# The first eight slices of activations and weights, issued on two queues in turn

## The chip, the cores and the metric

One Trainium2 chip, all eight cores, one program on each. The metric is the device time of the slowest core in microseconds. Each core works on one block of 128 tokens (and on the block before it, which its window needs), with all the weights, so every core reads the whole of the weights from HBM by itself. No core waits for another.

## The reference

One layer with a sequence of 1024 tokens and a width of 1024, all in f32:

```
x = x + 0.5 * swiglu_ffn(rms_norm(x, ffn1_norm[l]), ffn1_w_gu[l], ffn1_w_down[l])
h = rms_norm(x, mix_norm[l])
q, k, v, c_pre, b_post, u, g_attn, g_conv = split_cols(h @ w_in[l], IN_WIDTHS)
...
x = x + merged @ w_out[l]
x = x + memory_cross_attention(rms_norm(x, xattn_norm[l]), rms_norm(mem, mem_norm[l]), ...)
x = x + 0.5 * swiglu_ffn(rms_norm(x, ffn2_norm[l]), ffn2_w_gu[l], ffn2_w_down[l])
return rms_norm(x, final_norm)
```

Only the beginning matters here: the first line, and of it the product of the normed x with the first columns of `ffn1_w_gu`, whose inner width is 2816.

## The kernel before

The weights come as one stream of blocks of 128 x 1024 f32 (512 KB), in the order in which TensorE uses them. Products are made in three passes for accuracy: ScalarE makes the high part of a block (L834), VectorE the rest (L1112), and TensorE multiplies high by high, high by low and low by high (L452 to L454).

The first four blocks are cut finer, so that work can start early. They lie in HBM as eight slices, one for each group kt of 128 channels of x. A slice holds x transposed for that group (128 x 256, both token tiles) and half a weight block (128 x 512), 384 KB together; its tile is called `begin`. ScalarE takes slice after slice: it scales and rounds the part of x (L843, to hT) and rounds the part of the weights (L875, to wsp), VectorE makes the low parts (L1124, L1163), and TensorE multiplies. Ahead of that ScalarE needs the constants (`held`, gains among them), which it fetches itself (L867).

SyncE issues the stream, in this order: the eight slices (L357), the whole blocks 4 to 7 (L348, tile `raw`, eight buffers), the activations x by tokens (L362, tile `xs`, 1024 KB), and then blocks 8 to 11; from there on each block waits until a buffer is free. SyncE's queue and ScalarE's are two hardware queues (q1 and q10 in the profile), GpSimd's a third; all are served by the core's 16 DMA engines.

The first two chunks of 256 columns of the first feed-forward need four blocks each: chunk 0 the eight slices, chunk 1 the whole blocks 4 to 7. The norm is applied afterwards: ScalarE squares xs (L879), takes the root (L883), converts block 8 (L834), loads another function table and makes the SiLU of chunk 0 with 1/rms as its scale (L898); VectorE multiplies by the other half (L1273). TensorE turns the result of chunk 0 with four transposes (L519) after it has done the products of chunk 1. These transposes are the first work of TensorE that depends on xs.

TensorE runs 15 small products on a matrix of ones (L607) until the first slice is there.

Of the kernel before, what the change touches and what calls it, by code (L numbers as in the profile page):

```python
# [14 lines left out]
P = 128  # L15
D, S, F, M = 1024, 1024, 2816, 256
HALF = 512
DT, MT = D // P, M // P
# [69 lines left out]
SLICE = 2 * P + HALF  # L88
# [35 lines left out]
def hs(h):  # L124
    return slice(h * HALF, (h + 1) * HALF)
# [6 lines left out]
def build(nc, x, mem, memT, weights, consts, places, final_gain, out):  # L132
    with ExitStack() as ctx:
# [3 lines left out]
        def sem(name):  # L137
            return ctx.enter_context(nc.semaphore(name))

        def overlay(*groups):  # L140

            size = lambda g: sum(int(np.prod(s[1:])) * (2 if d == BF16 else 4) for _, s, d in g)
            found, biggest = [], max(groups, key=size)
            for g in groups:
                if g is not biggest:
                    with ExitStack() as inner:
                        found += [inner.enter_context(nc.sbuf_tensor(*t)) for t in g]
            found += [ctx.enter_context(nc.sbuf_tensor(*t)) for t in biggest]
            byname = {t.name: t for t in found}
            return [byname[n] for g in groups for n, _, _ in g]  # L150
# [52 lines left out]
        first_in = [sem(f"first_in{kt}") for kt in range(DT)]  # L203
# [57 lines left out]
        first = begin[:, :].rearrange("p (k n) -> p k n", k=DT)  # L261
# [22 lines left out]
        def laid(n, count):  # L284

            at = DT * P * SLICE + (n - HALVED) * P * BLOCK
            return weights[at:at + count * P * BLOCK].rearrange("(a p n) -> p a n", a=count, p=P)

        def lows(n):
            return low_made, n + 1  # L290

# [50 lines left out]
        @block.sync  # L342
        def _(sp):
            def fetch(k):

                if k >= RAW:
                    sp.wait_ge(*lows(RING[k - RAW]))
                sp.dma_start(raw[:, k % RAW:k % RAW + 1, :], laid(RING[k], 1)).then_inc(raw_in[k % RAW], 16)  # L348

            def fetch_ahead(k):  # L350
                sp.wait_ge(block_done, END[("mk", 5)])
                n = 2 * AHEAD_PAIRS[k]
                sp.dma_start(ahead[:, 2 * k:2 * k + 2, :], laid(n, 2)
                             ).then_inc(ahead_in[k], 16)

            for kt in range(DT):
                sp.dma_start(first[:, kt, :], weights[kt * P * SLICE:(kt + 1) * P * SLICE].rearrange("(p n) -> p n", p=P)  # L357
                             ).then_inc(first_in[kt], 16)
            for k, n in enumerate(RING):
                fetch(k)  # L360
                if n == RAW - 1:
                    sp.dma_start(xs[:, :, :], x).then_inc(x_in, 16)  # L362
                if n in AHEAD_AT:
                    fetch_ahead(AHEAD_AT.index(n))
            sp.wait_ge(scaled_out[0], 1)
            sp.dma_start(out[:, hs(0)], result[:, hs(0)]).then_inc(out_done, 16)
            sp.wait_ge(out_done, 32)
# [81 lines left out]
        def _(pe):  # L449
# [12 lines left out]
            def rows(step, blocks, outs, tokens, source, norm=None, in_the_middle=None):  # L462

                for b in blocks:
                    n = FIRST[step] + b
                    if n >= HALVED:
                        pe.wait_ge(*lows(n))
                    for k in range(2):
                        kt = 2 * b + k
                        if n < HALVED:  # L470
                            pe.wait_ge(*((half_low, n + 1), lows(n))[k])
                        if norm is not None:
                            pe.wait_ge(h_low, channel(norm, kt))
                        for o, cols in zip(outs, tokens):
                            ins = three(o, both(source, kt, cols), parts(n, k * HALF, (k + 1) * HALF),
                                        kt == 0, kt == DT - 1)
                        if k == 0 and in_the_middle:
                            in_the_middle()
                    ins.then_inc(block_done, 1)
# [340 lines left out]
        def _(e):  # L820
# [44 lines left out]
                e.activation(kmT[:, j, :], bank[MK_BANK[j]][:, 0:M], ACT.Copy).then_inc(mk_made, 1)  # L865

            e.dma_start(held[:, :], consts).then_inc(const_in, 16)  # L867
            e.wait_ge(made_consts, 2)
            e.activation(junk[:, 0:1], ones[:, 0:1], ACT.Copy)
            e.wait_ge(const_in, 16)  # L870
            for kt in range(2 * HALVED):
                n, k = divmod(kt, 2)
# [708 lines left out]
```

## Time and profile before

| | before |
|---|---|
| median of 3 runs | 501.26 us (501.12 to 501.39) |
| profiled execution, its own time | 501.26 us |
| span of the slowest core (core 3) | 499.7 us |
| spans of the eight cores | 498.5 to 499.7 us |
| TensorE busy | 98% of the span |
| VectorE, ScalarE busy | 77%, 66% |
| DMA, mean over the span | 252 GB/s |

The time of an execution is the span, from the first to the last instruction of the slowest core, and what lies around it. Busy times of TensorE are modelled for the ends of pipelined products, so the 98% does not say that it runs at its peak. The views read are the chain of waits, the timeline of single engines, the list of waits, the spans of the cores, the list of DMA issues with the time from issue to landing, and the table of busy times by stretches. All rows are of core 3, the slowest, where nothing else is said.

### The profile page before, as it was taken

Reading aid. Unit: us, or ns where it says so; the run is one execution under the profiler, and the core shown is the slowest. Engines: PE = TensorE matmul, PEld = TensorE weight load, DVE = VectorE, ACT = ScalarE, POOL = GpSimd, SP = SyncE. Lnnn points to the kernel's source line nnn. Section 1 sums busy time; section 2 is a strip of 40 time slices with the busy share of each in tenths; the row PEclk is TensorE's granted clock in tenths of the full one; section 3 lists DMA queues with packets and bytes.
Section 4 is the critical chain, followed back from the end, with each engine's and each line's share of the span. In section 5 each row is a group of like instructions: output and inputs, shape, how many; then the busy total and the mean of one; then the engine's idle time right before and its main releaser. Section 6 shows DMA issues by size and latency. Waiting matters only on the chain.

```text
span 499.7 us, 8359 instructions; the slowest of 8 cores (498.5 to 499.7 us)
## 1 busy us (share of the span) xinstructions
PE 487.7 (98%) x2528; PEld 413.3 (83%) x2528; DVE 384.7 (77%) x496; ACT 329.3 (66%) x469; POOL 39.9 (8%) x72
## 2 busy tenths in 40 slices
PE   7999999999999999999999999999999999999994
PEld 6778888888888888988999888889788878888883
DVE  4779675876978587658988987986934979999794
ACT  5585444447535444579787888768864889888682
POOL 1003210111010000101121001200000100000001
PEclk9999999999999999999999999999999999999998
DMA  7997996745865766549977698999999999998961
GB/s 228 327 340 224 295 320 230 247 129 179 223 177 190 206 194 210 162 133 296 297 225 238 216 277 242 267 330 331 290 328 339 338 321 322 288 282 249 326 202 43
DMA packets 34875, 125.67 MB, mean 252 GB/s; under 512 B 4176, under 2 KB 4304, under 8 KB 34448
## 3 DMA queue, kind: packets, MB, share of 16 engines
q1 hardware_dynamic: 31632, 114.57, 72.3%
q0 software_dynamic: 2912, 10.23, 7.7%
q8 instruction: 22, 0.36, 0.3%
q10 hardware_dynamic: 288, 0.34, 0.2%
q14 instruction: 21, 0.17, 0.2%
HBM read 124.53 MB, written 0.59 MB: 250 GB/s over the span
## 4 chain that ended last, share of the span: by engine, by line
PE 88%; DMA 4%; DVE 2%; issue 2%; SPq 2%; ACT 1%; DVEq 0%; ACTq 0%
PE bank L452 25%; PE bank L454 25%; PE bank L453 24%; PE bank L494 4%; DMA raw<-in_weights 4%; PE bank L495 2%; PE bank L519 1%; PE bank L676 1%; DVE wsp L1112 1%; PE bank L556 1%; SPq L357 1%; SPq L348 1%; PE bank L780 1%; PE bank L662 1%; PE bank L574 1%
## 5 line engine op out<-in xcount | busy, mean ns | idle before, releaser
L834 ACT ACTIVATE wsp<-raw 128x1024 fp32r<-128x1024 f32 x204 | 212.3, 1059 | 96.2 <-PE bank L454 78.1
L1112 DVE TENSOR_TENSOR wsp<-raw,wsp 128x1024 fp32r<-128x1024 f32 x204 | 241.4, 1226 | 14.4 <-ACT wsp L834 13.3
L452 PE MATMUL bank<-wsp,hT 128*128 128x512 f32 x376 | 149.2, 397 | 2.6 <-DVE wsp L1163 1.4
L454 PE MATMUL bank<-wsp,hT 128*128 128x512 f32 x376 | 146.8, 390 | 0.0
L453 PE MATMUL bank<-wsp,hT 128*128 128x512 f32 x376 | 146.5, 390 | 0.0
L452 PEld LDWEIGHTS bank<-wsp,hT 128*128 128x128 f32 x376 | 70.6, 188 | 20.6 <-issue 6.9
L454 PEld LDWEIGHTS bank<-wsp,hT 128*128 128x128 f32 x376 | 70.6, 188 | 15.1
L453 PEld LDWEIGHTS bank<-wsp,hT 128*128 128x128 f32 x376 | 70.7, 188 | 13.6
L452 PE MATMUL bank<-wsp,actT 128*128 128x512 f32 x132 | 53.0, 402 | 0.0
L454 PE MATMUL bank<-wsp,actT 128*128 128x512 f32 x132 | 51.6, 391 | 0.0
L453 PE MATMUL bank<-wsp,actT 128*128 128x512 f32 x132 | 51.5, 390 | 0.0
L1273 DVE SCALAR_TENSOR_TENSOR act<-bank,rstd,sil 128x256 f32<-128x256 f32 x33 | 15.0, 481 | 20.9 <-ACT sil L898 20.5
L494 PE MATMUL bank<-hT,wsp 128*128 128x260 f32 x128 | 30.7, 335 | 0.0
L454 PEld LDWEIGHTS bank<-wsp,actT 128*128 128x128 f32 x132 | 24.8, 188 | 5.4
L495 PE MATMUL bank<-hT,wsp 128*128 128x130 f32 x128 | 28.7, 224 | 0.0
L452 PEld LDWEIGHTS bank<-wsp,actT 128*128 128x128 f32 x132 | 24.8, 188 | 4.6
L453 PEld LDWEIGHTS bank<-wsp,actT 128*128 128x128 f32 x132 | 24.9, 188 | 4.5
L495 PEld LDWEIGHTS bank<-hT,wsp 128*128 128x128 f32 x128 | 24.5, 192 | 0.1
L494 PEld LDWEIGHTS bank<-hT,wsp 128*128 128x128 f32 x128 | 24.1, 188 | 0.1
L898 ACT ACTIVATE sil<-bank,rstd 128x256 f32<-128x256 f32 x33 | 14.4, 470 | 14.9 <-PE bank L454 14.8
L374 POOL DMA_DIRECT2D rep<-rel_dram x32 | 15.8, 499 | 82.7 <-DVE hot L1225 78.2
L1225 DVE SCALAR_TENSOR_TENSOR hot<-rep,held,inrange 128x1024 fp32r<-128x1024 bf16 x8 | 10.3, 1285 | 14.4 <-PE bank L556 14.3
(193 smaller groups left out, 579.0 us busy)
## 6 DMA issues: line engine op xcount, KB each, us to landing
raw<-in_weights SPq DMA_DIRECT2D x204, 512.0 KB, 6.9
begin<-in_weights SPq DMA_DIRECT2D x8, 384.0 KB, 7.9
ahead<-in_weights SPq DMA_DIRECT2D x3, 1024.0 KB, 11.8
rep<-rel_dram POOLq DMA_DIRECT2D x32, 64.0 KB, 5.4
xs<-in_x SPq DMA_DIRECT2D x1, 1024.0 KB, 18.8
begin<-in_mem POOLq DMA_DIRECT2D x1, 1024.0 KB, 10.8
begin<-in_memT POOLq DMA_DIRECT2D x1, 1024.0 KB, 16.4
ahead_bias<-in_weights POOLq DMA_DIRECT2D x1, 1024.0 KB, 11.5
```

Of the source, the lines that this page charges most:

```text
L348: sp.dma_start(raw[:, k % RAW:k % RAW + 1, :], laid(RING[k], 1)).then_inc(raw_in[k % RAW], 16)
L374: pool.dma_start(rep[32 * g:32 * g + 32, r % 2, :], bass.AP(rel_dram, (g * KEYS // 4 + r * KPR) * P, [[0, 32], [1, KPR * P]])).then_inc(re ...
L452: pe.matmul(o, lhs[0], rhs[0], start=start, stop=False)
L453: pe.matmul(o, lhs[0], rhs[1], start=False, stop=False)
L454: return pe.matmul(o, lhs[1], rhs[0], start=False, stop=stop)
L494: pe.matmul(o[:, 0:2 * CONV_TOK], w_high, hT[:, :, kt, conv_tokens], start=kt == 0, stop=False)
L495: ins = pe.matmul(o[:, 0:CONV_TOK], w_low, hT[:, 0, kt, conv_tokens], start=False, stop=kt == DT - 1)
L834: e.activation(wsp[:, n % SPLIT, 0, :], come(n), ACT.Copy).then_inc(high_made, 1)
L898: e.activation(sil[:, c % 2, i, :], gu_bank(f, c, i)[:, 0:FC], ACT.Silu, scale=rstd[:, 3 if f else 0, t:t + 1]).then_inc(silu_done, 1)
L1112: e.tensor_tensor(wsp[:, n % SPLIT, 1, :], come(n), wsp[:, n % SPLIT, 0, :].bitcast(F32), ALU.subtract).then_inc(low_made, 1)
L1225: e.scalar_tensor_tensor(out=hot[:, :, :].rearrange("p k q -> p (k q)"), in0=rep[:, r % 2, :], scalar=lim[:, 1:2], in1=inrange[:, :], op0= ...
L1273: e.scalar_tensor_tensor(out=act[:, c % 2, i, :], in0=gu_bank(f, c, i)[:, FC:], scalar=rstd[:, 3 if f else 0, t:t + 1], in1=sil[:, c % 2, ...
```

## The change

The slices with even numbers stay on SyncE's queue. Those with odd numbers are issued by ScalarE, directly behind its constants and ahead of its first wait. Data, sizes, destinations and semaphores are the same; nothing waits for anything new.

```diff
+        def slice_of(kt):
+            return weights[kt * P * SLICE:(kt + 1) * P * SLICE].rearrange("(p n) -> p n", p=P)
...
-            for kt in range(DT):
-                sp.dma_start(first[:, kt, :], weights[kt * P * SLICE:(kt + 1) * P * SLICE].rearrange("(p n) -> p n", p=P)
-                             ).then_inc(first_in[kt], 16)
+            for kt in range(0, DT, 2):
+                sp.dma_start(first[:, kt, :], slice_of(kt)).then_inc(first_in[kt], 16)
             for k, n in enumerate(RING):
                 fetch(k)
...
             e.dma_start(held[:, :], consts).then_inc(const_in, 16)
+            for kt in range(1, DT, 2):
+                e.dma_start(first[:, kt, :], slice_of(kt)).then_inc(first_in[kt], 16)
             e.wait_ge(made_consts, 2)
             e.activation(junk[:, 0:1], ones[:, 0:1], ACT.Copy)
```

SyncE's instructions from the start of the program, before (`begin` is a slice, `raw` a whole block, `xs` the activations; the numbers are partitions x elements):

```order
L357 DMA begin<-in_weights 128x768 x8
L348 DMA raw<-in_weights 128x1024 x4
L362 DMA xs<-in_x 128x2048
L348 DMA raw<-in_weights 128x1024 x4
L348 DMA raw<-in_weights 128x1024 [waits low_made] x141
```

and in the changed kernel, whose lines have other numbers:

```order
L360 DMA begin<-in_weights 128x768 x4
L351 DMA raw<-in_weights 128x1024 x4
L364 DMA xs<-in_x 128x2048
L351 DMA raw<-in_weights 128x1024 x4
L351 DMA raw<-in_weights 128x1024 [waits low_made] x141
```

Four slices are gone from the head of the list; the four whole blocks and xs stand four places further ahead.

ScalarE's instructions from the start of the program, before (`held` are the constants; `first_in0` and the like tell that a slice has landed):

```order
L867 DMA held<-in_consts 128x146
L869 ACTIVATE junk<-ones 128x1 [waits made_consts]
L843 ACTIVATE hT<-begin,held 128x256 [waits const_in,first_in0]
L875 ACTIVATE wsp<-begin 128x512
L843 ACTIVATE hT<-begin,held 128x256 [waits first_in1]
```

and in the changed kernel:

```order
L869 DMA held<-in_consts 128x146
L871 DMA begin<-in_weights 128x768 x4
L873 ACTIVATE junk<-ones 128x1 [waits made_consts]
L845 ACTIVATE hT<-begin,held 128x256 [waits const_in,first_in0]
L879 ACTIVATE wsp<-begin 128x512
L845 ACTIVATE hT<-begin,held 128x256 [waits first_in1]
```

The four issues came in between the constants and the first activation (with which a function table is loaded); the order of the work on the slices is as before.

## Rows read from the trace of the kernel before

**Rows 1.** Chain of waits, 0 to 60 us: start us, us, what

```profile
10.02 20.91 DMA raw<-in_weights
```

**Rows 2.** Timeline: start us, us, engine, line, operation [idle before <- releaser]

```profile
27.03 1.06 ACT L879 ACTIVATE junk<-xs 128x1024 bf16<-128x1024 f32 x1 [2.49 <-DMA xs<-in_x]
...
29.70 1.28 ACT L898 ACT_TABLE_LOAD   x1
...
30.99 0.84 ACT L898 ACTIVATE sil<-bank,rstd 128x256 f32<-128x256 f32 x2
...
32.60 0.63 PE L519 MATMUL bank<-ident,act 128*128 128x128 f32 x4 [1.22 <-DVE act L1273]
```

**Rows 3.** Waits of TensorE after 30 us: us in total, times, longest

```profile
PE bank L519 <- DVE act L1273: 1.2, 1, 1.2
```

**Rows 4.** Spans of the cores, with the granted clock

```profile
core 2: 499.4 us, clock 0.997
core 3: 499.7 us, clock 0.996
core 4: 499.1 us, clock 0.999
...
core 6: 498.6 us, clock 0.996
```

**Rows 5.** Timeline of core 2: first whole block on ScalarE, the transposes

```profile
18.19 1.06 ACT L834 ACTIVATE wsp<-raw 128x1024 fp32r<-128x1024 f32 x1 [0.81 <-DMA raw<-in_weights]
...
32.50 0.63 PE L519 MATMUL bank<-ident,act 128*128 128x128 f32 x4 [0.61 <-DVE act L1273]
```

**Rows 6.** Timeline of the issues and of ScalarE's first table load

```profile
1.06 4.26 SPq L357 DMA_DIRECT2D begin<-in_weights  x8
1.07 0.41 ACTq L867 DMA_DIRECT2D held<-in_consts  x1
...
1.57 1.28 ACT L869 ACT_TABLE_LOAD   x1 [1.57 <-POOL ones L379]
...
5.37 2.73 SPq L348 DMA_DIRECT2D raw<-in_weights  x4
...
8.14 0.69 SPq L362 DMA_DIRECT2D xs<-in_x  x1
```

**Rows 7.** DMA issues, first of each: count, KB, us from issue to landing

```profile
begin<-in_weights SPq DMA_DIRECT2D x1, 384.0 KB, 3.7
held<-in_consts ACTq DMA_DIRECT2D x1, 73.0 KB, 3.9
...
raw<-in_weights SPq DMA_DIRECT2D x1, 512.0 KB, 12.2
...
xs<-in_x SPq DMA_DIRECT2D x1, 1024.0 KB, 18.8
```

**Rows 8.** Timeline: slices 0, 1, 7 and two blocks on ScalarE, then TensorE

```profile
5.14 0.51 ACT L843 ACTIVATE hT<-begin,held 128x256 fp32r<-128x256 f32 x1 [2.07 <-DMA held<-in_consts]
...
6.69 0.51 ACT L843 ACTIVATE hT<-begin,held 128x256 fp32r<-128x256 f32 x1 [0.53 <-DMA begin<-in_weights]
...
16.50 0.51 ACT L843 ACTIVATE hT<-begin,held 128x256 fp32r<-128x256 f32 x1 [0.40 <-DMA begin<-in_weights]
...
17.68 1.06 ACT L834 ACTIVATE wsp<-raw 128x1024 fp32r<-128x1024 f32 x1
...
20.22 0.47 PE L452 MATMUL bank<-wsp,hT 128*128 128x512 f32 x1
...
21.73 1.06 ACT L834 ACTIVATE wsp<-raw 128x1024 fp32r<-128x1024 f32 x1 [0.41 <-DMA raw<-in_weights]
```

**Rows 9.** Stretches: us, busy by engine, granted clock, DMA share, GB/s

```profile
6.00:8.00 2.00, 1.26 (x9) 0.97 (x8) 1.60 (x4) 1.19 (x3) 0.00 (x0) 1.00 0.88 223
8.00:10.00 2.00, 2.00 (x9) 1.41 (x8) 1.44 (x3) 1.03 (x2) 0.00 (x0) 1.00 1.04 303
...
20.00:24.00 4.00, 3.99 (x18) 3.15 (x18) 2.48 (x5) 2.64 (x3) 0.00 (x0) 1.00 1.00 342
```

## The prediction

> **What bounds the kernel now.** I read the chain of waits first, over the first 60 us of the slowest core. Its longest step is a weight block that is said to be on its way for 20.91 us until the first SiLU [rows 1]. That step is inferred, so I read the timeline of the same stretch: the SiLU at 30.99 stands directly behind a table load of 1.28 us that began at 29.70, and everything on ScalarE back to the square at 27.03 follows without a long gap. The square had waited 2.49 us for xs, the activations [rows 2]. So the first thing that TensorE cannot do without is the end of xs: 27.03 square, 30.99 SiLU, then VectorE's gating, 32.60 the four transposes of L519, before which TensorE stood idle for 1.22 us.
>
> What comes behind that point is fixed. After 30 us the longest wait of TensorE is that one, 1.2 us [rows 3]; the list has only two more, both shorter. From the start of L519 to the end of the span core 3 takes 499.7 - 32.60 = 467.1 us and core 2 takes 499.4 - 32.50 = 466.9 us [rows 2, 4, 5]. So the span is the start of L519 plus about 467 us, and the change is worth what it moves that start on the latest core. Two paths end there: the xs path (xs lands, then 32.60 - 27.03 = 5.57 us to L519), and the TensorE path (all eight slices and four whole blocks multiplied). On core 3 the second one is ready 1.22 us before the first, on core 2 0.61 us [rows 2, 5].
>
> **The change part by part.** Nothing is added in bytes. The profiled execution took 501.26 us, of which 499.7 us are its span; the 1.56 us around it are taken as they are, and it equals the median of the runs, 501.26.
>
> *SyncE.* Four issues leave its list. Eight of them took 4.26 us, so four are 2.1 us, and xs would be issued at about 6.0 us instead of 8.14 [rows 6]. Issue is not what xs waits for: it lands 18.8 us after its issue, against 3.7 us for the first slice, of 384 KB to xs's 1024 KB [rows 7]. It stands in line behind 8 x 384 + 4 x 512 = 5120 KB. Behind the same 5120 KB it stands afterwards, 3584 on SyncE's queue and 1536 on ScalarE's. If the engines move the same bytes in a second, xs lands when it did: 0 us. The cover is that line of data, some 15 us deep.
>
> *ScalarE.* Four issues come in between its constants and its table load. One such issue took it 0.41 us, on SyncE the mean was 0.53 [rows 6]: 1.6 to 2.1 us, so the table load begins near 3.1 to 3.6 rather than at 1.57. They are hidden by the 2.07 us in which ScalarE waited for the constants before its first real work at 5.14 [rows 8]. If the issues were slower, the first slice would be split some tenths late, and that too is covered, since the second slice comes later now (next step). 0 us, at most some tenths that TensorE makes up while it waits for slices.
>
> *The order in which slices land.* This is where the change acts. Today slices land one after the other; ScalarE takes them at 5.14, 6.69 and so on to 16.50 for the eighth, and the first whole block at 17.68 [rows 8]. With two queues open, each of the DMA engines has two lists. What it does then, the start of the kernel shows once: the constants (128 rows of 584 bytes on ScalarE's queue) and slice 0 (128 rows of 3 KB on SyncE's) were issued together and landed 3.9 and 3.7 us later [rows 7]. Equal numbers of rows took equal time, though one set is a fifth of the other in bytes. So I take it that the two queues are served row by row in turn. Then slice 0 lands with the constants as now; slice 1 no longer precedes slice 2 but lands beside it, a slice later than today; 3 lands beside 4, 5 beside 6, and slice 7, the last on ScalarE's queue, lands beside the first whole block, which is queued fifth on SyncE's. That block lands no later than today (the same bytes are ahead of it): 5.37 + 12.2 = 17.6 us on core 3, where 5.37 is its issue [rows 7, 6].
>
> *What TensorE loses by it.* At 17.6 ScalarE has slice 7 still to split. From its start on slice 7 to its start on the whole block were 17.68 - 16.50 = 1.18 us. So it starts on the block at about 18.8, 1.15 us later than at 17.68, and TensorE's first product with it moves from 20.22 to 21.4 [rows 8]. From there TensorE is busy through to L519 either way. On core 3 these 1.15 us fit into the idle 1.22: L519 stays at 32.60, and the core ends at 499.7. On core 2 the block was split at 18.19, as it landed; slice 7 now goes ahead of it, +1.18, and the idle time there is 0.61: L519 at 32.50 + 0.57, end at 499.4 + 0.57 = 500.0 [rows 4, 5]. The other cores end at 499.1 (core 4) or earlier; core 6, were it to have no slack at all, would come to 498.6 + 1.18 = 499.8 [rows 4]. So core 2 sets the end: 500.0 + 1.56 = 501.5 us, 0.3 above before. Bounds of this term: 0, if slice 7 still lands first, and the whole 1.18, if in another execution the latest core has no slack: 499.7 + 1.18 + 1.56 = 502.4. I take core 2's 0.57, since its rows give both the shift and the slack.
>
> TensorE also waits longer in between, for slices 1, 3 and 5. Its clock does not suffer by the rows: with 1.26 us busy in 2.00, the granted clock was 1.00 [rows 9], which is the 2.4 GHz level.
>
> *A rule that speaks against a gain.* The same rows show the DMA engines full, at a DMA share of 1.04 and 303 GB/s between 8 and 10 us, from one queue [rows 9]. The Trainium skill, "DMA: Bandwidth & Descriptors", section "Issuing engines are not separate DMA queues", says that DMAs from whatever engine run on the same 16 DMA engines and interleave, so that a second issuer saves only the issuing time. By that rule the first rival below is worth nothing and the sum stays 501.5; no row here has two hardware queues loaded for long, so the trace can't confirm it yet.
>
> **The rivals.**
> 1. *Two lists per DMA engine move more.* For it: between 6 and 8 us the rate was 223 GB/s, and 303 from 8 to 10, while later it was 342 [rows 9]. If the first dip goes, (342 - 223) x 2 / 342 = 0.7 us are won on both paths, 501.5 - 0.7 = 500.8. If the stretch from 8 to 20 us ran at 342 as well, 12 x 39 / 342 = 1.4 us more: 499.4. Against it: the DMA share in these stretches is 0.88 and 1.04 already. Chance 0.13, of which 0.07 falls below 500.26.
> 2. *Turns go by whole transfers, ScalarE's first.* Then the slices come in today's order, nothing shifts, and core 3 keeps the end: 501.3. The row on the constants fits it too, if slice 0's share came just ahead. The Trainium skill, same page, section "Queues, rings and completion order", has turns of whole packets of 9 to 17 descriptors; that would lead here or to 501.5, by which queue has the turn. Chance 0.12.
> 3. *ScalarE's queue falls behind* (slower than before). SyncE's list goes on without a stop into whole blocks and xs, so a queue that gets fewer turns delivers slice 7 late, while TensorE's products need it before any block. If SyncE's queue had two thirds of the bytes, it would have moved some 3.2 MB, its four slices and three blocks, by the time that ScalarE's 1.6 MB are in; slice 7 would land about where the third block does, near 21.7 [rows 8]. ScalarE's start on the first block then is 21.7 + 1.2 = 22.9 instead of 17.68, 5.2 later; less 1.22 of slack, L519 comes 4.0 later: 505.3. It decides from 0.7 us behind the first block on core 2 (500.0 + 0.7 reaches 500.7, 1.0 over 499.7); at 303 GB/s that is 0.21 MB, so from a share of ScalarE's queue under some 42%. Against it: the equal landing of constants and slice 0. For it: those were rows of 584 bytes, for under 4 us, and it was the beginning of both lists. Chance 0.15.
>
> **How the numbers follow.** The forecast, pairs landing together at an unchanged rate, has 0.60: 501.5 us, with 501.3 to 502.4 as its own range. A measurement of this kernel tells 0.2%, 1.0 us, from no change, so the limits are 500.26 and 502.26. The forecast leaves 0.05 above the upper limit, rival 3 adds 0.15: slower 0.20. Faster is the lower part of rival 1, 0.07. Within is the rest, 0.73. Leaving out the lower part of rival 1 and most of rival 3 (0.13), the range is 500.4 to 502.6.
>
> **What would show it.** In the profile after: SyncE issues four slices and xs near 6.0; xs's square stays at 26 to 27 us; ScalarE's table load near 3.3, its first split at 5 to 6.7 as now; splits in pairs, slices 1 and 2 back to back, 7 directly ahead of the first block, which begins near 18.8; TensorE's wait ahead of L519 gone or under 0.2 us on most cores, and the cores' ends closer together. A square clearly before 26 us on all cores would show rival 1; slice 7 landing behind the second block, rival 3; splits spaced as today, rival 2. The prediction is wrong in its mechanism if L519 moves on a core while neither slice 7 nor xs did.

## The result and the profile after

The changed kernel took 502.78 us in the median, 501.32 for the kernel before timed beside it: ratio 1.0025, with a 95% interval of 1.0013 to 1.0037. One of the eight executions of each kernel took over 520 us; such slow executions, in which some cores have a lower clock throughout, are left out of this ratio and of every mean below. Put on the 501.26 us of before, the ratio gives 502.5. The profiled execution took 502.55 us, with these spans of the cores (last column: the granted clock):

```profile
core 0: 499.9 us, clock 0.996
core 1: 500.2 us, clock 0.993
core 2: 499.5 us, clock 0.993
core 3: 500.9 us, clock 0.993
core 4: 500.0 us, clock 0.998
core 5: 500.3 us, clock 0.993
core 6: 500.5 us, clock 0.993
core 7: 499.1 us, clock 0.996
```

Core 3 is again the slowest, 1.2 us behind its 499.7 of before [rows 4]. The new thing is in the last column: five cores at 0.993, where before none shown was under 0.996.

The timeline of core 3, issues and ScalarE (columns as in [rows 2]; L845 was L843, L836 was L834, L883 was L879):

```profile
1.07 1.99 SPq L360 DMA_DIRECT2D begin<-in_weights  x4
...
1.50 2.35 ACTq L871 DMA_DIRECT2D begin<-in_weights  x4
...
3.94 1.28 ACT L873 ACT_TABLE_LOAD   x1 [3.94 <-issue]
...
6.04 0.59 SPq L364 DMA_DIRECT2D xs<-in_x  x1
...
6.52 0.51 ACT L845 ACTIVATE hT<-begin,held 128x256 fp32r<-128x256 f32 x1 [1.08 <-DMA held<-in_consts]
...
10.00 0.51 ACT L845 ACTIVATE hT<-begin,held 128x256 fp32r<-128x256 f32 x1 [2.44 <-DMA begin<-in_weights]
...
10.93 0.50 ACT L845 ACTIVATE hT<-begin,held 128x256 fp32r<-128x256 f32 x1
...
18.21 0.51 ACT L845 ACTIVATE hT<-begin,held 128x256 fp32r<-128x256 f32 x1 [1.22 <-DMA begin<-in_weights]
...
19.15 2.00 ACT L836 ACTIVATE wsp<-raw 128x1024 fp32r<-128x1024 f32 x2
...
26.82 1.06 ACT L883 ACTIVATE junk<-xs 128x1024 bf16<-128x1024 f32 x1 [2.46 <-DMA xs<-in_x]
```

ScalarE waits 2.44 us for slice 1 and then takes slice 2 without a wait: by then that was there too. Slice 7 comes at 18.21 instead of 16.50, the first whole block right behind it. xs is issued 2.1 us earlier and its square begins at 26.82, where it was 27.03 [rows 2]. Over the eight cores slice 1 is taken at 9.31 us in the mean instead of 7.48, the square begins at 26.26 instead of 26.32, and the transposes at 33.14 instead of 32.06.

TensorE of core 3 (L521 was L519):

```profile
8.60 0.47 PE L454 MATMUL bank<-wsp,hT 128*128 128x512 f32 x1 [1.29 <-DVE wsp L1167]
...
12.07 0.47 PE L454 MATMUL bank<-wsp,hT 128*128 128x512 f32 x1 [1.85 <-DVE wsp L1167]
...
13.19 0.63 PE L455 MATMUL bank<-wsp,hT 128*128 128x512 f32 x1
...
16.49 0.40 PE L454 MATMUL bank<-wsp,hT 128*128 128x512 f32 x1
...
34.23 0.60 PE L521 MATMUL bank<-ident,act 128*128 128x128 f32 x4
```

At 9.84 the last product of slice 0 begins; then TensorE waits 1.85 us for slice 1. From 12.07 it never waits again until the transposes, which now wait for nothing either: the 1.22 us ahead of them [rows 2] are gone, and the TensorE path sets their start, not xs. And between 13.19 and 16.18 the products take 0.63 us instead of 0.40. The table of stretches says why (columns as in [rows 9]):

```profile
10.00:12.00 2.00, 0.23 (x2) 0.00 (x0) 1.36 (x3) 1.96 (x5) 0.00 (x0) 1.00 1.01 334
12.00:14.00 2.00, 1.93 (x6) 1.57 (x7) 2.00 (x5) 1.93 (x4) 0.33 (x1) 0.73 0.95 292
14.00:16.00 2.00, 2.00 (x6) 1.57 (x5) 1.19 (x3) 0.95 (x3) 1.24 (x3) 0.50 1.00 326
16.00:18.00 2.00, 2.00 (x9) 1.59 (x9) 1.83 (x4) 1.00 (x3) 0.00 (x0) 0.91 1.06 341
```

TensorE was busy for 0.23 us of the 2 us from 10 to 12; then the granted clock falls to 0.50, the 1.2 GHz level, and comes back between 16 and 18 us (the product at 16.49 takes 0.40 again). Cores 1, 2, 5 and 6 show the same. Core 0 had a longer wait and no fall; its product behind the wait for slice 1, and its transposes:

```profile
12.18 0.47 PE L454 MATMUL bank<-wsp,hT 128*128 128x512 f32 x1 [2.35 <-DVE wsp L1167]
...
32.84 0.60 PE L521 MATMUL bank<-ident,act 128*128 128x128 f32 x4
```

and the same two of core 5, with the fall:

```profile
11.03 0.47 PE L454 MATMUL bank<-wsp,hT 128*128 128x512 f32 x1 [2.31 <-DVE wsp L1167]
...
33.13 0.60 PE L521 MATMUL bank<-ident,act 128*128 128x128 f32 x4
```

From the first product behind the wait to the transposes core 0 takes 20.66 us and core 5 22.10; cores 1, 2, 3 and 6 take 22.10, 22.12, 22.16 and 22.11. Both numbers come back in the experiments. Cores 4 and 7, without a fall, take 21.29 and 21.48, with a further wait of 0.48 and 0.61 us in them. So **the new start of the transposes is that product plus 20.5 to 20.9 us of work, plus later waits, plus some 1.4 where the clock fell.** From there to the end nothing changed: 500.9 - 34.23 = 466.7 us on core 3, 467.1 before.

### The profile page after: what moved, and what is told of

Its sections match the earlier page's. It is cut to its first block, busy times and chain, and to the rows that moved or that the text cites. A ratio compares the mean times of both kernels' runs of the same rounds, so it can differ in the third digit from the quotient of the medians.

```text
span 500.9 us, 8359 instructions; the slowest of 8 cores (499.1 to 500.9 us)
## 1 busy us (share of the span) xinstructions
PE 489.1 (98%) x2528; PEld 415.8 (83%) x2528; DVE 384.1 (77%) x496; ACT 329.6 (66%) x469; POOL 39.8 (8%) x72
## 4 chain that ended last, share of the span: by engine, by line
PE 95%; DMA 2%; DVE 1%; ACT 1%; issue 1%; ACTq 0%; DVEq 0%
PE bank L454 28%; PE bank L456 27%; PE bank L455 27%; PE bank L496 4%; DMA begin<-in_weights 2%; PE bank L497 2%; PE bank L521 1%; PE bank L678 1%; PE bank L558 1%; PE bank L782 1%; PE bank L664 1%; PE bank L576 1%; PE bank L763 1%; DVE wsp L1116 0%; PE bank L566 0%
## 5 line engine op out<-in xcount | busy, mean ns | idle before, releaser
L836 ACT ACTIVATE wsp<-raw 128x1024 fp32r<-128x1024 f32 x204 | 212.7, 1060 | 97.3 <-PE bank L456 86.1
L454 PEld LDWEIGHTS bank<-wsp,hT 128*128 128x128 f32 x376 | 71.0, 189 | 20.6 <-issue 6.5
```

The source lines that it names most:

```text
L454: pe.matmul(o, lhs[0], rhs[0], start=start, stop=False)
L836: e.activation(wsp[:, n % SPLIT, 0, :], come(n), ACT.Copy).then_inc(high_made, 1)
```

## Experiments

The expectations name four theories. A, the clock: TensorE stands still behind slice 0, its clock falls on some cores, and that is the loss. B: the late landing itself, with a fall or without. C: the second queue itself costs something, by whatever way. D: slice 7, which the forecast looked at, is the whole loss. A and B both follow from the order in which slices land; C doesn't. In the table "fall" counts core records whose mean clock over the execution is 0.9945 or less, our marker for the five cores above (0.993; the others have 0.996 or more). It misses falls: core 4 of e2's profile and core 6 of e3's fell and have 0.995. Spans are means over all cores and executions, in us. Three lots were run (e, g and h), each on a chip of its own with its own runs of the kernel before: 499.10, 499.17 and 499.12 us, and falls on 5 of 696 core records.

| run | slices by queue | ratio to before, 95% | span | falls | span with fall | without |
|---|---|---|---|---|---|---|
| after | two, in turn | 1.0025 (1.0013 to 1.0037) | 499.96 | 22 of 56 | 500.52 | 499.61 |
| h1_after_again | the same | 1.0033 (1.0023 to 1.0043) | 500.17 | 23 of 80 | 500.63 | 499.98 |
| e2_one_queue_pairs | one: 0 2 1 4 3 6 5, block, 7 | 1.0013 (1.0001 to 1.0024) | 499.51 | 15 of 88 | 500.45 | 499.32 |
| h2_one_queue_again | the same | 1.0014 (1.0005 to 1.0023) | 499.61 | 22 of 88 | 500.15 | 499.43 |
| e4_swap_1_2 | one: 0 2 1 3 4 5 6 7 | 1.0017 (1.0006 to 1.0027) | 499.50 | 22 of 80 | 500.22 | 499.22 |
| h3_swap_fill | as e4, 3 small products | 1.0013 (1.0003 to 1.0024) | 499.29 | 12 of 96 | 500.75 | 499.08 |
| e1_fill | as after, 7 small products | 1.0015 (1.0004 to 1.0026) | 499.83 | 1 of 80 | 501.80 | 499.81 |
| g1_fill3 | as after, 3 small products | 1.0015 (0.9999 to 1.0032) | 499.83 | 6 of 72 | 501.40 | 499.69 |
| g2_three_on_act | SyncE 0 1 3 5 7, ScalarE 2 4 6 | 1.0013 (1.0000 to 1.0025) | 499.40 | 15 of 96 | 500.07 | 499.27 |
| g4_seven_late | one, only 7 behind a block | 1.0007 (0.9996 to 1.0018) | 499.37 | 3 of 80 | 501.53 | 499.28 |
| e3_half_rows | two, halves of each slice | 1.0032 (1.0020 to 1.0045) | 500.42 | 9 of 80 | 501.19 | 500.32 |
| g3_xs_early | as before, xs ahead of block 7 | 0.9997 (0.9986 to 1.0007) | 499.20 | 0 of 88 | | 499.20 |

**The order without the second queue.** From the kernel before (`fetch_slice` holds the DMA call as it was):

```diff
-            for kt in range(DT):
+            for kt in (0, 2, 1, 4, 3, 6, 5):
+                fetch_slice(kt)
             for k, n in enumerate(RING):
                 fetch(k)
+                if k == 0:
+                    fetch_slice(7)
```

> The kernel before, all on SyncE's queue, but the slices are issued in the order 0, 2, 1, 4, 3, 6, 5, first whole block, 7: slice 1 lands when slice 2 lands now, slice 7 behind the first block, as two queues in turn made them land. ScalarE issues nothing more. Theories A and B: as the changed kernel, 502.0 to 502.6, with clock dips behind the wait for slice 1 on several cores (A) or without (B). Theory C: as before, 501.3.

The ratio is 1.0013. Slices are taken as with two queues (slices 1, 2 and 7 at 9.50, 10.43 and 17.75 us in the mean of the cores; after: 9.31, 10.25 and 17.92), transposes start at 32.91 (33.14), and the clock falls on 15 of 88. So the order alone makes a loss, with no issue on ScalarE's queue. It is about half of that of the changed kernel: the rest is looked at below.

**Only slices 1 and 2 exchanged.**

```diff
-            for kt in range(DT):
+            for kt in (0, 2, 1, 3, 4, 5, 6, 7):
```

> The kernel before, one queue, with only slices 1 and 2 exchanged in the order of issue: slice 1 lands one slice, about 1.7 us, later, and nothing else moves. Theory A: TensorE's wait between slice 0 and slice 1 grows from 0.3 to about 2 us, the clock falls on some cores, 501.8 to 502.5. Theory B: TensorE loses the 1.7 us at slice 1 but waits less at the later slices, 501.3 to 501.5, no dip. Theory C: 501.3.

The ratio is 1.0017, with falls on 22 of 80: one slice one place later gives as much as all pairs do. Cores 1 and 5 of its profile, one after the other (product behind the wait for slice 1, transposes):

```profile
11.16 0.47 PE L452 MATMUL bank<-wsp,hT 128*128 128x512 f32 x1 [1.79 <-DVE wsp L1163]
...
31.84 0.63 PE L519 MATMUL bank<-ident,act 128*128 128x128 f32 x4
```

```profile
11.33 0.47 PE L452 MATMUL bank<-wsp,hT 128*128 128x512 f32 x1 [2.69 <-DVE wsp L1163]
...
33.44 0.60 PE L519 MATMUL bank<-ident,act 128*128 128x128 f32 x4
```

It is 20.68 us at the full clock on core 1, 22.11 with the fall on core 5 (0.63 and 0.52 granted from 12 to 14 and 14 to 16 us). Without the fall core 1's transposes start as early as on a good core of before.

**Only slice 7 late.** From the kernel before, slice 7 alone is issued behind the first whole block.

```diff
-            for kt in range(DT):
+            for kt in range(DT - 1):
+                fetch_slice(kt)
             for k, n in enumerate(RING):
                 fetch(k)
+                if k == 0:
+                    fetch_slice(DT - 1)
```

> The kernel before, one queue, with slice 7 issued behind the first whole block and nothing else moved. The prediction's term: slice 7 and the block are split 1.18 us later than the block now, which the slack of 1.22 us (core 3) and 0.61 (core 2) takes up but for some tenths: slowest core +0.3, 501.5 to 501.8, no dips. Theory A, the clock alone: 501.3. Theory D, slice 7 is the whole loss: 502.5.

The ratio is 1.0007, not told from no change. Here, with the others in order, TensorE does run up against slice 7; core 4 of its profile:

```profile
20.87 0.47 PE L457 MATMUL bank<-wsp,hT 128*128 128x512 f32 x1 [1.79 <-DVE wsp L1168]
...
33.23 0.60 PE L524 MATMUL bank<-ident,act 128*128 128x128 f32 x4
```

This is the step that the forecast described, and seven of the eight cores wait for slice 7 here, 0.42 to 1.79 us. The price fits the forecast's 0.3 us: 0.35 by the ratio, 0.2 in the mean span, both too small to be told from none. In the changed kernel it doesn't happen: behind the long wait TensorE is so late that slice 7 is there in time, and seven of the eight cores wait for nothing after 15 us (core 4: 0.48 us at 17.88).

**Two queues with slice 1 kept early.** From the changed kernel: SyncE issues 0, 1, 3, 5 and 7, ScalarE 2, 4 and 6.

```diff
-            for kt in range(0, DT, 2):
+            for kt in (0, 1, 3, 5, 7):
...
-            for kt in range(1, DT, 2):
+            for kt in (2, 4, 6):
```

> Two queues, but SyncE issues 0, 1, 3, 5, 7 and then the first whole block, ScalarE 2, 4, 6: the pairs are 1 with 2, 3 with 4, 5 with 6, and slice 7 is ahead of the first block again. Theory D, slice 7 behind the first block sets the late start of the transposes: back to 501.3 but for dips. Theory A and B': slice 1 beside slice 2 is what counts: dips as in the changed kernel, 502.0 to 502.5.

The ratio is 1.0013. The second slice is taken at 8.82 us in the mean (9.31 after, 7.48 before), so it is still not as early as on one queue; the transposes of the profiled execution start at 32.36. Better than after by its median, though the intervals overlap.

**Products that fill the wait.** Small products on the matrix of ones, as at the start, into a bank that nobody reads, behind those of slice 0. Seven and then three of them in the changed kernel, three with slices 1 and 2 exchanged:

```diff
+                        if norm == 0 and kt == 0:
+                            for _ in range(FILL):
+                                pe.matmul(bank[7][:, 0:P], ones[:, :], ones[:, :], start=True, stop=True)
```

> The changed kernel with seven more products of ones by ones in TensorE's list right behind those of slice 0 (some 2.3 us of work, into a bank that nobody reads then), so that TensorE is busy while it waits for slice 1. Theory A, the clock: the excess over the forecast comes from TensorE's granted clock, which fell to 0.50 for some 3 us after the wait for slice 1. Then the clock stays at 1.00 from 4 to 32 us on all cores, the transposes of L521 start near 32.6 to 32.9 everywhere, and the time is 501.5 to 501.8. Theory B, late landing alone: slices land as in the changed kernel, so the time stays near 502.5. Theory C, the second queue itself (ScalarE's issues, contention of the two lists): near 502.5 as well.

> The changed kernel with three instead of seven filler products behind slice 0 (about 1.0 us, less than the shortest wait for slice 1, 1.8 us), so that the filler cannot delay slice 1's products. Theory A, the clock causes the excess over the forecast: far fewer cores than in the changed kernel (22 of 56 listed with a mean clock under 0.995) show a dip, the mean span falls from 499.96 to about 499.6, which is that of the changed kernel's cores without a dip, and the time is 501.7 to 502.0. Theory B, late landing alone: spans as in the changed kernel, 502.5.

> One queue, slices 1 and 2 exchanged, and three filler products behind slice 0's. Theory A: the exchange cost only through the clock (its cores without a dip had a mean span of 499.22, before 499.09), so with the filler the dips go from 22 of 80 to a few, the mean span to 499.2 to 499.3, and the time to 501.3 to 501.6. Theory B, the late landing itself: 502.2 stays.

The falls nearly go (1 of 80, 6 of 72) or become half as many (12 of 96), but the time hardly follows: 1.0015 and 1.0015 against 1.0025, 1.0013 against 1.0017, all with overlapping intervals. Two reasons can be read. Seven products take 1.72 us, and on core 0 slice 1 was ready before they ended. With three, TensorE gets ahead at the full clock and then waits for the next late slice: core 7 of g1_fill3 (wait for slice 1, for slice 3, transposes):

```profile
11.94 0.47 PE L455 MATMUL bank<-wsp,hT 128*128 128x512 f32 x1 [0.94 <-DVE wsp L1171]
...
15.82 0.47 PE L455 MATMUL bank<-wsp,hT 128*128 128x512 f32 x1 [0.88 <-DVE wsp L1171]
...
33.67 0.52 PE L525 MATMUL bank<-ident,act 128*128 128x128 f32 x3
```

So a part of the 1.4 us of a fall can be time in which TensorE would have waited anyway. The fall's price on its core is shown; its share of the kernel's time the fills didn't measure.

The record can be sorted for it. With one queue and slice 1 late (e2, h2, e4, h3), the eight executions without a fall on any core took 501.55 us in the mean, as the kernel before did on those two chips (501.57), and the 36 with a fall 502.38. There the loss goes with the falls, as theory A has it; h3 agrees by its mean span, 499.29, which is inside the forecast for A, while its twelve falls, spread over nine of twelve executions, still set the time of most of them. With two queues it stays unclear: without a fall e1's nine executions took 502.24, and g1's four 502.05, where the kernel before took 501.95 on g1's chip. This is a sorting of runs that were made for something else, not an experiment.

**The whole again, beside the order on one queue.** The changed kernel and e2's, in one lot:

> The changed kernel once more, on the same chip and beside the next run, to compare two queues in turn with one queue that lands the slices in the same order. Theory A with landing order alone: both have the same mean span and the same share of cores with a dip. Theory C, the second queue adds something of its own: this one is slower than the next by some 0.3 to 0.5 us in the mean span of all cores, as the earlier runs (499.96 against 499.51, on different chips) suggest.

> One queue with the slices in the order 0, 2, 1, 4, 3, 6, 5, first whole block, 7, beside the run above. Landing order alone: mean span as the run above, near 499.6 to 499.9. Theory C: near 499.5, with fewer dips.

The ratios are 1.0033 (1.0023 to 1.0043) against 1.0014 (1.0005 to 1.0023): the intervals touch and no more. Falls are as frequent in both (23 of 80, 22 of 88), and cores without one differ as well, 499.98 against 499.43. So theory C holds some part: two queues are slower than one with the same order by 0.56 us in the mean span. In the profiles the transposes start at 33.09 against 32.79 us, and the slices don't show why: slice 1 is taken at 9.45 and 9.40 us, the first block at 18.85 and 18.77, xs at 26.46 and 26.68, all means of eight cores. The longest core of h1's profile, core 6 with 502.5 us, started its transposes at 33.00 as others did, and lost 2.5 us later; its waits between 390 and 410 us (columns as in [rows 3]):

```profile
PE bank L454 <- DVE hT L1128: 1.5, 2, 1.0
PE bank L576 <- DVE xs L1156: 1.4, 1, 1.4
```

On core 5 these are 0.5 and 0.2 us. Whether that comes of the second queue or of chance, one execution can't say: the cause of this part stays open.

**Two queues with every slice in order.** From the changed kernel: each slice cut into two halves of 64 rows, one on each queue, so that slices land in order; the small products at the start raised from 15 to 22, and ScalarE waits for both halves.

```diff
-            for kt in range(0, DT, 2):
-                sp.dma_start(first[:, kt, :], slice_of(kt)).then_inc(first_in[kt], 16)
+            for kt in range(DT):
+                sp.dma_start(first[0:HD, kt, :], slice_of(kt)[0:HD, :]).then_inc(first_in[kt], 16)
...
-            for kt in range(1, DT, 2):
-                e.dma_start(first[:, kt, :], slice_of(kt)).then_inc(first_in[kt], 16)
+            for kt in range(DT):
+                e.dma_start(first[HD:P, kt, :], slice_of(kt)[HD:P, :]).then_inc(first_in[kt], 16)
```

> Two queues with the order kept: partitions 0 to 63 of every slice on SyncE's queue, 64 to 127 on ScalarE's, so both lists reach the same slice together. ScalarE issues eight instead of four, so its table load begins near 5.5 and its first split near 7.2; TensorE gets 22 products of ones ahead of slice 0 instead of 15 to cover that. Theories A and B: slices land one after the other as before, the clock stays at 1.00, 501.3 to 501.6. Theory C: twice the issues on ScalarE and two lists all the way, 502.5 or more.

The ratio is 1.0032, no better than the changed kernel: ScalarE's eight issues hold its first split back. ScalarE of core 3, issues, table load and first split:

```profile
1.48 5.32 ACTq L871 DMA_DIRECT2D begin<-in_weights  x8
6.90 1.28 ACT L873 ACT_TABLE_LOAD   x1 [6.90 <-issue]
...
8.30 0.49 ACT L845 ACTIVATE hT<-begin,held 128x256 fp32r<-128x256 f32 x1
```

The first split, at 5.71 us in the mean before, now starts at 8.35, as soon as the issues and the table load let it; SyncE's eight take 5.48 us, and xs is squared at 27.27 in the mean. This is not a test of the second queue alone.

**xs early.** Only the xs path is shortened: in the kernel before, xs goes ahead of the last of the four whole blocks, and its square a block earlier on ScalarE and VectorE.

```diff
             for k, n in enumerate(RING):
-                fetch(k)
                 if n == RAW - 1:
                     sp.dma_start(xs[:, :, :], x).then_inc(x_in, 16)
+                fetch(k)
...
-            keep(RAW)
+            keep(RAW - 1)
...
-                keep(SPLIT + 2)
```

> The kernel before with xs issued ahead of the last of the first four whole blocks (block 7) instead of behind it; ScalarE and VectorE square xs ahead of splitting that block. If the xs path sets the start of L519, as the timeline of before says, xs lands some 1.5 us earlier, at about 25.4, L519 is bound by TensorE's own work and starts at 31.2 to 32.0, and the time falls by 0.3 to 0.7 us to 500.6 to 501.0. If TensorE's path sets it, the block that is now late costs as much as it gives: 501.3 or more.

The ratio is 0.9997 (0.9986 to 1.0007). Core 3 squares xs at 25.07 instead of 27.03, and its transposes start without a wait for the gating, but at 32.74: TensorE now waits for the block that xs overtook.

```profile
29.90 0.47 PE L452 MATMUL bank<-wsp,hT 128*128 128x512 f32 x1 [1.19 <-DVE wsp L1112]
```

So the wait of 1.22 us was moved, not won. Whether xs could come early without making block 7 late was not tried. No run beat the kernel before.

## Why the prediction was right or wrong

The forecast was 0.3 us slower, within what a measurement tells from no change; measured is a loss of 0.25%, 1.25 us, a little beyond that bound of 1.0, with an interval that reaches below it. By the ratio that is 502.5: inside the range of 500.4 to 502.6, just above the forecast's own 501.3 to 502.4. That it is inside is luck: the upper part of the range was priced for slice 7 and for rival 3, and neither made the loss; the repeat, h1, gives 502.9.

**Issues on SyncE and ScalarE: right.** xs is issued at 6.04 (forecast 6.0) and gains 0.2 us on core 3, 0.06 in the mean. ScalarE's four took 2.35 us, a little over the bound of 2.1; the table load began at 3.94 and was over before the constants were there, for which ScalarE waited 1.08 us more.

**Landing in pairs: right.** ScalarE splits slices 1 and 2 back to back, 7 ahead of the first block, this at 19.15 (18.8). In the mean of the cores slice 1 is taken at 9.31, where slice 2 was taken at 9.26, and slice 5 at 14.82, where slice 6 was. Whether turns go by rows or by bytes these slices can't tell, as they are equal in both.

**Slice 7 sets the loss: wrong for this kernel.** The mechanism exists (g4) at about the price forecast, but its place is taken by slice 1. So the sign that TensorE's wait ahead of the transposes would be gone came true on all cores by another route, and the cores' ends did not move closer together: 499.1 to 500.9 against 498.5 to 499.7.

**The step that failed: "TensorE also waits longer in between, for slices 1, 3 and 5. Its clock does not suffer by the rows".** It was priced at 0, and both of its halves cost. First the wait. Core 0, which had no idle time ahead of its transposes before and no fall after, shows it alone. Before, its product behind the wait for slice 1 and its transposes were

```profile
10.11 0.47 PE L452 MATMUL bank<-wsp,hT 128*128 128x512 f32 x1 [0.55 <-DVE wsp L1163]
...
31.54 0.63 PE L519 MATMUL bank<-ident,act 128*128 128x128 f32 x4
```

Afterwards they start at 12.18 and 32.84: 2.07 us late at slice 1, 1.30 at the transposes, and the span grew from 498.5 to 499.9. On core 3 before, slice 1's first product was

```profile
8.77 0.47 PE L452 MATMUL bank<-wsp,hT 128*128 128x512 f32 x1
```

and TensorE was ready for the transposes at 32.60 - 1.22 = 31.38, 22.6 us later, 2 us more than the 20.6 of pure work: those were small gaps ahead of later slices. Starting at 12.07 it loses 3.3 us, gets back these 2 and the 1.22 of slack, and is even: 12.07 + 20.66 = 32.73 against 32.60. On core 4 it doesn't quite come out even, and its span is the longest without a fall: 500.0, the number forecast for core 2 by another route. Second the clock. The row at 1.26 us busy in 2.00 [rows 9] was no proof for a stretch with 0.23. Core 3 got another 22.16 - 20.66 = 1.5 us, 500.9 instead of some 499.4 (32.73 + 466.7), where it was 499.7 before. So the fall makes the whole of the 1.2 us by which core 3 is later in this profile.

**Rival 1, more bandwidth: out.** On core 3, 303 GB/s between 8 and 10 us [rows 9] became 277, 342 between 20 and 24 became 331, and the square came at 25.70 to 26.82 us on the eight cores, not before 26 on all. The Trainium skill, "DMA: Bandwidth & Descriptors", section "Issuing engines are not separate DMA queues", says that a second issuer saves only the time of issuing; these rates agree, and the 2.1 us that xs's issue came earlier were worth nothing.

**Rivals 2 and 3: out.** Slices don't come in the order of before, and ScalarE's queue kept its share: on core 3 slice 7 is taken at 18.21, ahead of the first block at 19.15, not near the 21.7 of rival 3.

What is shown and what isn't: that the order makes a loss without the second queue (e2, h2, e4); that a fall costs its core some 1.4 us from the same product to the transposes (after, e4). Only argued, by the sorted executions: that with one queue the falls are nearly the whole loss. Not settled: how much of the changed kernel's 1.25 us is the clock, since the fills changed it little, and where the 0.56 us between h1 and h2 lie.

## What to carry to other kernels

Where a pipeline starts on pieces that arrive one by one, count from each piece the work that must still follow it to the next fixed point: the piece whose arrival plus rest is the latest sets the time, and that can be the second one, not the last. Here two queues delivered the earlier piece of each pair about when the later one had come, at the same rate. And price a new wait of TensorE on the clock too, with rows of several cores: behind like waits some kept the full clock here and others lost it.

## What the runs showed of the hardware that was not expected

The length of the wait doesn't tell whether the clock falls. In the profiles of after, h1, h2, e2, e4 and h3, waits for slice 1 of 1.82 to 2.69 us were followed by a fall on 14 cores, and waits of up to 2.65 us on other cores were not. Core 3 of h2_one_queue_again went from 12.46 to 32.95 at the full clock behind 2.28 us, though its stretch from 10 to 12 us looks like that of the changed kernel's core 3 above:

```profile
10.00:12.00 2.00, 0.18 (x1) 0.00 (x0) 0.97 (x2) 1.62 (x4) 0.00 (x0) 1.00 0.99 325
12.00:14.00 2.00, 1.54 (x7) 1.33 (x8) 2.00 (x5) 2.00 (x5) 0.09 (x1) 1.00 1.04 315
14.00:16.00 2.00, 2.00 (x11) 1.65 (x10) 1.43 (x4) 1.02 (x3) 1.59 (x3) 1.00 0.95 339
```

In the changed kernel 45 of 136 core records show the mark, in the kernel before 5 of 696. What decides it on a given core was not found.
